# Strassen in the last projection of a decoder layer: two slabs of five instead of one of three

## The chip, the cores and the metric

The kernel runs on one core of a Trainium2 chip. The metric is the device time of one execution in microseconds (us), lower is better. Five engines run at once, each in its own program order, and wait for each other through semaphores: TensorE (PE in the profile; its weight loads are PEld), VectorE (DVE), ScalarE (ACT), GpSimd (POOL) and SyncE (SP), which issues the transfers from memory.

## The reference

A decoder layer on 256 tokens of width 2048, all float32: an input projection, two groups of mixing heads (RWKV-7 and differential attention), an output projection, a layer norm, a squared-ReLU MLP of width 8192, and a last layer norm. The change touches the MLP's second product alone:

```python
h = jnp.square(jax.nn.relu(x @ w_ff1[l])) @ w_ff2[l]      # hidden (256 x 8192) @ w_ff2 (8192 x 2048)
x = _layer_norm(DEEPNORM_ALPHA * x + h, ln2_gain[l], ln2_bias[l])
```

## The kernel before

**Float32 in three products.** TensorE multiplies rounded operands. So each operand is split: ScalarE copies it into a rounded tile (`whi` of a weight slab, `shi` of the hidden values) and VectorE subtracts that from the original, which gives the remainder (`wlo`, `slo`). A product is high x high + low x high + high x low: three matmuls of 128x512.

**Slabs.** `w_ff2` comes in 64 slabs of 1 MB (128 x 2048), numbered n = 0 to 63. Slabs 0 to 31 (first sweep) make the output columns 0 to 1023, slabs 32 to 63 (second sweep) the columns 1024 to 2047. A slab holds two blocks of 128 rows by 1024 columns, and goes with two blocks of 128 hidden values for two tiles of 128 tokens: as a 2x2 by 2x2 product of blocks, 8 products of blocks, 24 matmuls (`rows`). These are the plain slabs here.

**Strassen slabs.** For the slabs in `QUADS`, the same product is made of 7 products of blocks, 21 matmuls (`quad`): two of the blocks themselves, and five that use sums of blocks. The sums of weight blocks (`tsum`, four of 128x512) are made by VectorE in `quad_sums`, the sums of hidden blocks (`asum`) by GpSimd. ScalarE rounds both (`thi`, `ashi`, in `quad_sums_hi`), VectorE makes their remainders (`tlo`, `aslo`, in `quad_sums_lo`), and of the slab itself only three of the four blocks are rounded (`hi_own`, `lo_own`). Each of `tsum`, `thi`, `tlo`, `asum`, `ashi`, `aslo` exists once. Four of the seven products go to accumulators that stand to the end of the sweep; after the sweep's last Strassen slab, VectorE adds them into the residual in three parts (`shared_taken`).

**Order of the work.** Each engine's program is unrolled over n. `stage` has four buffers: the load of slab n waits until the remainder of slab n - 4 is made. `whi`, `wlo`, `shi`, `slo` have two buffers: what is made for slab n waits until TensorE has finished slab n - 2 (`s_used`). On VectorE, the step of slab n is, in this order: the remainders of the sums (`quad_sums_lo(n)`, Strassen slabs only), the hidden remainder (`split`), the weight remainder (`lo`, or `lo_own`), and then the sums for slab n + 2, if that is a Strassen slab (`quad_sums(n + 2)`). On ScalarE: the rounded hidden values, the rounded weights, then the rounded sums of slab n + 1, if that is a Strassen slab. In n = 33 to 36 VectorE also adds and measures a quarter of the first sweep's output (`add_and_measure`), and after its last sums GpSimd multiplies two quarters by the gain (line 2402).

**What TensorE waits for.** A plain slab starts when `shi`, `slo` and `whi` of it are there, and needs `wlo` after 8 of its 24 matmuls. A Strassen slab starts under the same conditions, needs `tlo` and `aslo` (`s_ql`) after 4 of its 21 matmuls, and `wlo` after 18.

Of the kernel before, what the change touches and what calls it, by code (L numbers as in the profile page):

```python
# [50 lines left out]
G_END = G_FF2 + DFF // P  # L51
NST, NHL = 4, 2

QUADS = (tuple(range(4, 29, 3)), tuple(range(38, 60, 3)))
QUAD = QUADS[0] + QUADS[1]


# [52 lines left out]
def build(nc, t):  # L110

    ctx = ExitStack()
    with ctx:
# [216 lines left out]
        def f(ap):  # L330
            return ap.bitcast(F32)
# [49 lines left out]
        def sweep(n):  # L381
            return n // (DFF // P // 2)
# [7 lines left out]
        def quad_no(n):  # L390
            return QUAD.index(n)

        def quads_to(h):
            return len(QUADS[0]) + h * len(QUADS[1])

        def rounded_count(n, i):
            return 2 * quad_no(n) + sweep(n) + i
# [35 lines left out]
        def tok(a):  # L433
            return slice(P * a, P * a + P)
# [94 lines left out]
        def _(pe):  # L529
# [668 lines left out]
            def quad(n):  # L1198

                g, h, b, k = G_FF2 + n, sweep(n), n % 2, quad_no(n)  # L1200
                w, first, end = g % NHL, n == QUADS[h][0], n == QUADS[h][-1]
                plain = {(a, kk): (shi[b][:, kk, tok(a)], slo[b][:, kk, tok(a)]) for a in range(TT_) for kk in range(2)}
# [31 lines left out]
            for n in range(LAST_PAIR):  # L1234
                h, local = sweep(n), n % (DFF // P // 2)
                if local == 0:
                    pe.wait_ge(s_sum, N_FF1 - 1 + h)
                    if h:
                        pe.wait_ge(s_pd, 8)
                if n in QUAD and n == QUADS[h][0]:  # L1240
                    if h:
# [39 lines left out]
        def _(act):  # L1281
            def A(out, in_, func, **kw):
                return act.activation(out, in_, func, **kw)  # L1283

            def hi(g, k0):

                act.wait_ge(s_stage[k0 % NST], (g - k0) * 4 + 16 * (k0 // NST + 1))
                if not (isinstance(g, int) and g < 2):
                    act.wait_ge(s_used, g - 1)
                A(whi[k0 % NHL][:, :], stage[k0 % NST][:, :], ACT.Copy).then_inc(s_hi, 1)  # L1290
# [8 lines left out]
            def split(src, g, n, h):  # L1299

                act.wait_ge(s_used, g - 1)
                A(shi[h][:, :, :], src, ACT.Copy).then_inc(s_ahi, 1)
# [346 lines left out]
            def hi_own(g):  # L1649

                act.wait_ge(s_stage[g % NST], 16 * (g // NST + 1))
                act.wait_ge(s_used, g - 1)
                A(whi[g % NHL][:, 512:SLAB], stage[g % NST][:, 512:SLAB], ACT.Copy).then_inc(s_hi, 1)

            def quad_sums_hi(n):

                k = quad_no(n)
                if k:
                    act.wait_ge(s_used, G_FF2 + QUAD[k - 1] + 1)
                act.wait_ge(s_qs, 3 * k + 3)  # L1660
                A(thi[:, :, :], tsum[:, :, :], ACT.Copy).then_inc(s_qh, 1)
                act.wait_ge(s_pl, 2 * NB + 3 * k + 3)
                A(ashi[:, :, :], asum[:, :, :], ACT.Copy).then_inc(s_qh, 1)

            def shared_copied(h):

                act.wait_ge(s_used, G_FF2 + QUADS[h][-1] + 1)
                act.wait_ge(s_ql, 2 * quads_to(h))
                A(tsum[:, 0, :], ps[:, shared_bank(h, 0), :], ACT.Copy).then_inc(s_qh, 1)

            for n in range(1, LAST_PAIR + 2):
                g, m = G_FF2 + n, n % (DFF // P // 2)
                if n <= 4:
                    act.wait_ge(s_ff, n + 1 if n < 4 else N_FF1)
                if n in QUAD:
                    split(hid[:, 2 * m:2 * m + 2, :], g, None, n % 2)
                    hi_own(g)
                elif n == LAST_PAIR + 1:
                    act.wait_ge(s_stage[g % NST], 16 * (g // NST + 1))
                    act.wait_ge(s_used, G_FF2 + QUAD[-1] + 1)  # L1680
                    A(whi_end[:, :], stage[g % NST][:, :], ACT.Copy).then_inc(s_hi, 1)
                    split(hid[:, 2 * m:2 * m + 2, :], g, None, n % 2)
                else:
                    split(hid[:, 2 * m:2 * m + 2, :], g, None, n % 2)
                    hi(g, g)
                if n + 1 in QUAD:
                    quad_sums_hi(n + 1)
                if n - 1 == QUADS[sweep(n)][-1]:
                    shared_copied(sweep(n))
# [10 lines left out]
        def _(dve):  # L1700
# [58 lines left out]
            n = 0  # L1759
# [333 lines left out]
            def split(src, n, h, used):  # L2093
                dve.wait_ge(s_ahi, n + 1)
                if used is not None:
                    dve.wait_ge(s_used, used)
                TTn(slo[h][:, :, :], src, f(shi[h][:, :, :]), ALU.subtract).then_inc(s_alo, 1)  # L2097
# [128 lines left out]
            def lo_own(g):  # L2226

                dve.wait_ge(s_hi, g + 1)
                TTn(wlo[g % NHL][:, 512:SLAB], stage[g % NST][:, 512:SLAB], f(whi[g % NHL][:, 512:SLAB]), ALU.subtract
                    ).then_inc(s_lo, 1)  # L2230

            def pair_of_hidden(n):
                m = n % (DFF // P // 2)
                return hid[:, 2 * m:2 * m + 2, :]
# [17 lines left out]
            def quad_sums_lo(n):  # L2252

                k = quad_no(n)
                if k:
                    dve.wait_ge(s_used, G_FF2 + QUAD[k - 1] + 1)
                dve.wait_ge(s_qh, rounded_count(n, 1))
                TTn(tlo[:, :, :], tsum[:, :, :], f(thi[:, :, :]), ALU.subtract).then_inc(s_ql, 1)
                dve.wait_ge(s_qh, rounded_count(n, 2))
                TTn(aslo[:, :, :], asum[:, :, :], f(ashi[:, :, :]), ALU.subtract).then_inc(s_ql, 1)  # L2260

            def shared_taken(h, part):

                top, right, bottom, corner = (xres[:, a, quarter(2 * h + q)] for a, q in ((0, 0), (0, 1), (1, 0), (1, 1)))
                copied, v, z = (tsum[:, i, :] for i in range(3))
                p1, p5, p7, p6 = (ps[:, shared_bank(h, i), :] for i in range(4))
                if part == 0:
                    dve.wait_ge(s_ql, 2 * quads_to(h))
                    dve.wait_ge(s_used, G_FF2 + QUADS[h][-1] + 1)
                    dve.wait_ge(s_qh, 2 * quads_to(h) + h + 1)  # L2270
                    STT(top, top, ALPHA, p1, ALU.mult, ALU.add).then_inc(s_pd, 1)
                    TTn(v, p6, copied, ALU.subtract).then_inc(s_pd, 1)
                    dve.wait_ge(s_pd, 8 * h + 2)
                    TTn(z, p7, v, ALU.add).then_inc(s_pd, 1)
                elif part == 1:
                    STT(right, right, ALPHA, v, ALU.mult, ALU.add).then_inc(s_pd, 1)
                    dve.wait_ge(s_pd, 8 * h + 3)
                    STT(corner, corner, ALPHA, z, ALU.mult, ALU.add).then_inc(s_pd, 1)
                    dve.wait_ge(s_pd, 8 * h + 4)
                    TTn(right, right, p5, ALU.add).then_inc(s_pd, 1)  # L2280
                else:
                    dve.wait_ge(s_pd, 8 * h + 5)
                    TTn(corner, corner, p5, ALU.add).then_inc(s_pd, 1)
                    STT(bottom, bottom, ALPHA, z, ALU.mult, ALU.subtract).then_inc(s_pd, 1)
                    dve.wait_ge(s_pd, 8 * h + 8)

            for n in range(1, LAST_PAIR + 2):
                g, after = G_FF2 + n, n - QUADS[sweep(n)][-1]
                if n in QUAD:
                    quad_sums_lo(n)  # L2290
                if n <= LAST_PAIR:
                    split(pair_of_hidden(n), n, n % 2, g - 1)
                if n in QUAD:
                    lo_own(g)
                elif n == LAST_PAIR + 1:
                    dve.wait_ge(s_hi, g + 1)
                    TTn(wlo_end[:, :], stage[g % NST][:, :], f(whi_end[:, :]), ALU.subtract).then_inc(s_lo, 1)
                    split(pair_of_hidden(n), n, n % 2, g - 1)
                    shared_taken(1, 2)
                else:  # L2300
                    lo(g, g)
                if n + 2 in QUAD:
                    quad_sums(n + 2)
                if 1 <= after < 4 and n != LAST_PAIR:
                    shared_taken(sweep(n), after - 1)
                if 1 <= n - DFF // P // 2 < 5:
                    add_and_measure(1, *FIRST_SWEEP[n - DFF // P // 2 - 1])
# [169 lines left out]
```

## Time and profile before

| | before |
|---|---|
| median of 3 runs | 1239.99 us (1238.23 to 1243.81) |
| the profiled execution: its own time | 1239.0 us |
| the profiled execution: span | 1237.2 us |
| granted TensorE clock over the span | 0.997 |
| PE, DVE, ACT, POOL busy, share of the span | 99%, 70%, 50%, 11% |
| last projection, first to last matmul of slab 0 to 61 | about 884.7 to 1210 us of the span |

The span runs from the first to the last instruction; the execution's own time is 1.8 us longer. Busy shares are averages over stages that differ. A busy PE is not PE at its peak, since matmuls overlap: the start-to-start distance of slabs tells more than the duration of one matmul.

### The profile page before, as it was taken

The page shows a single profiled execution, that of the slowest core. Times are in us where ns is not written, and L with a number is a line of the kernel's source. Part 1 is how long each engine was busy: PE and PEld are TensorE (multiplying, and loading weights), DVE is VectorE, ACT ScalarE, POOL GpSimd, SP SyncE. Part 2 cuts the span into 40 slices and gives each one's busy share as a digit, 9 for nine tenths or more (in the row PEclk, how much of TensorE's full clock was granted, in tenths as well). Part 3 has the DMA queues.
Part 4 walks back from the last instruction along what each step waited for, and adds up shares of the span by engine and source line. Part 5 has one row for each costly group of instructions (what it writes and reads, how often), then busy time and mean ns, then how long its engine had stood idle before and what let it go on. Part 6 is the DMA issues. An engine that isn't in the chain of part 4 may idle for free.

```text
span 1237.2 us, 22985 instructions
## 1 busy us (share of the span) xinstructions
PE 1219.4 (99%) x9585; PEld 1033.4 (84%) x9585; DVE 860.7 (70%) x909; ACT 619.4 (50%) x674; POOL 137.7 (11%) x94
## 2 busy tenths in 40 slices
PE   8999999999999999999999999999999999999997
PEld 8888888888779878888888888888888888888884
DVE  5688888475766375765554545555689998889987
ACT  5754455546566254453334343434455555565552
POOL 0022112000000000055000000000122221022220
PEclk9999999999999999999999999999999999999998
DMA  9454465332431156635555554545565555555541
GB/s 338 146 213 173 171 246 198 104 138 104 157 117 54 39 222 225 261 105 202 179 194 185 188 193 180 201 174 201 173 269 204 204 204 205 174 206 203 202 168 69
DMA packets 34206, 222.38 MB, mean 180 GB/s; under 512 B 4717, under 2 KB 5101, under 8 KB 8782
## 3 DMA queue, kind: packets, MB, share of 16 engines
q1 hardware_dynamic: 34126, 221.21, 50.0%
q8 instruction: 62, 1.02, 0.3%
q14 instruction: 18, 0.15, 0.0%
HBM read 219.10 MB, written 2.10 MB: 179 GB/s over the span
## 4 chain that ended last, share of the span: by engine, by line
PE 55%; DVE 1%; ACT 0%; issue 0%; DVEq 0%
PE ps L531 55%; DVE stats L2135 0%; DVE xres L2132 0%; DVE xres L2325 0%; DVE xres L2323 0%; DVE xres L2313 0%; ACT xres L1283 0%; DVE xres L2317 0%; DVE moments L2138 0%; PE ps L1175 0%; DVE moments L2145 0%; ACT moments L1283 0%; DVE shift_diag L2339 0%; DVE moments L2144 0%; DVEq L2125 0%
## 5 line engine op out<-in xcount | busy, mean ns | idle before, releaser
L1708 DVE TENSOR_TENSOR wlo<-stage,whi 128x2048 fp32r<-128x2048 f32 x166 | 387.0, 2331 | 244.5 <-ACT whi L1283 243.7
L531 PE MATMUL ps<-acts,whi 128*128 128x512 f32 (+1 forms) x1728 | 535.0, 392 | 3.2 <-DVE wlo L1735 1.9
L1283 ACT ACTIVATE whi<-stage 128x2048 fp32r<-128x2048 f32 (+2 forms) x196 | 361.8, 1847 | 303.0 <-PE ps L531 297.4
L531 PEld LDWEIGHTS ps<-acts,wlo 128*128 128x128 f32 x1680 | 316.1, 188 | 72.1
L531 PE MATMUL ps<-acts,wlo 128*128 128x256 f32 x1680 | 334.9, 278 | 0.0
L531 PEld LDWEIGHTS ps<-acts,whi 128*128 128x128 f32 x1728 | 264.4, 189 | 7.7 <-DVE wlo L1735 2.1
L531 PE MATMUL ps<-whi,shi 128*128 128x512 f32 x402 | 110.8, 389 | 0.0
L531 PE MATMUL ps<-wlo,shi 128*128 128x512 f32 x402 | 110.8, 389 | 0.0
L531 PE MATMUL ps<-whi,slo 128*128 128x512 f32 x402 | 110.8, 389 | 0.0
L1283 ACT ACTIVATE shi<-hid 128x512 fp32r<-128x512 f32 x64 | 40.5, 633 | 127.9 <-PE ps L531 127.9
L531 PEld LDWEIGHTS ps<-wlo,shi 128*128 128x128 f32 x402 | 75.5, 188 | 15.7
L531 PEld LDWEIGHTS ps<-whi,slo 128*128 128x128 f32 x402 | 75.5, 188 | 15.6
L531 PEld LDWEIGHTS ps<-whi,shi 128*128 128x128 f32 x402 | 75.4, 188 | 15.5
L2393 POOL TENSOR_TENSOR asum<-hid 128x256 f32<-128x256 f32 x17 | 20.7, 1219 | 542.7 <-DVE hid L2215 311.8
L531 PE MATMUL ps<-whi,acts 128*128 128x512 f32 (+1 forms) x192 | 53.3, 365 | 1.8 <-POOL acts L2373 0.9
L2097 DVE TENSOR_TENSOR slo<-hid,shi 128x512 fp32r<-128x512 f32 x64 | 46.6, 728 | 11.3 <-ACT shi L1283 11.3
L531 PE MATMUL ps<-whi,oshi 128*128 128x512 f32 x128 | 51.0, 398 | 1.1 <-ACT yf L1283 0.9
L531 PE MATMUL ps<-wlo,oshi 128*128 128x512 f32 x128 | 50.0, 390 | 0.0
L531 PE MATMUL ps<-whi,oslo 128*128 128x512 f32 x128 | 49.9, 390 | 0.0
L2373 POOL TENSOR_TENSOR acts<-x1f,acts 128x512 fp32r<-128x512 f32 x5 | 6.4, 1287 | 335.9 <-ACT acts L1283 335.9
L531 PEld LDWEIGHTS ps<-whi,acts 128*128 128x128 f32 x192 | 32.8, 189 | 9.6 <-issue 5.6
L1283 ACT ACTIVATE TM_TT<-ps 128x512 f32<-128x512 f32 x36 | 19.8, 596 | 41.9 <-PE ps L531 41.9
(290 smaller groups left out, 1394.5 us busy)
## 6 DMA issues: line engine op xcount, KB each, us to landing
stage<-w_ff SPq DMA_DIRECT2D x128, 1024.0 KB, 4.8
stage<-w_in SPq DMA_DIRECT2D x48, 1024.0 KB, 4.9
stage<-w_out SPq DMA_DIRECT2D x16, 1024.0 KB, 4.8
stage<-w_in SPq DMA_DIRECT2D x6, 512.0 KB, 9.4
xstage<-xT SPq DMA_DIRECT2D x4, 512.0 KB, 7.5
TM_TT<-eyes SPq DMA_DIRECT2D x4, 512.0 KB, 7.5
xres<-x SPq DMA_DIRECT2D x1, 2048.0 KB, 9.4
gain<-ln_gain SPq DMA_DIRECT2D x2, 1024.0 KB, 7.7
```

Source lines behind the costliest of these rows:

```text
L531: return pe.matmul(out, lhsT, rhs, start=start, stop=stop, skip_group_check=True)
L1283: return act.activation(out, in_, func, **kw)
L1708: TTn(wlo[k0 % NHL][:, :], stage[k0 % NST][:, :], f(whi[k0 % NHL][:, :]), ALU.subtract).then_inc(s_lo, 1)
L2097: TTn(slo[h][:, :, :], src, f(shi[h][:, :, :]), ALU.subtract).then_inc(s_alo, 1)
L2373: PT(actlo[:, ks, tok(a)], x1f[:, ks, tok(a)], f(acthi[:, ks, tok(a)]), ALU.subtract).then_inc(s_x1l, 1)
L2393: PT(asum[:, 0:2, :], x[:, 1:2, :].broadcast_to([P, 2, P]), x[:, 0::3, :], ALU.subtract).then_inc(s_pl, 1)
```

## The change

The Strassen slabs are no longer each third slab (4, 7, ..., 28 and 38, 41, ..., 59: 17 in all), but two of each five (11 in the first sweep, 10 in the second). Where two Strassen slabs lie two apart, ScalarE rounds the sums and VectorE makes their remainders one step later than before: in the step of the Strassen slab itself, behind the hidden values, instead of ahead of them.

```diff
-QUADS = (tuple(range(4, 29, 3)), tuple(range(38, 60, 3)))
+QUADS = ((4, 6, 9, 11, 14, 16, 19, 21, 24, 26, 28), (37, 39, 42, 44, 47, 49, 52, 54, 57, 59))
...
                 if n in QUAD:
                     split(hid[:, 2 * m:2 * m + 2, :], g, None, n % 2)
+                    if n - 2 in QUAD:
+                        quad_sums_hi(n)
                     hi_own(g)
...
-                if n + 1 in QUAD:
+                if n + 1 in QUAD and n - 1 not in QUAD:
                     quad_sums_hi(n + 1)
...
-                if n in QUAD:
+                if n in QUAD and n - 2 not in QUAD:
                     quad_sums_lo(n)
                 if n <= LAST_PAIR:
                     split(pair_of_hidden(n), n, n % 2, g - 1)
                 if n in QUAD:
+                    if n - 2 in QUAD:
+                        quad_sums_lo(n)
                     lo_own(g)
```

The two first hunks stand in ScalarE's program, the last in VectorE's. The bytes that are loaded stay the same.

## Rows read from the trace of the kernel before

**Rows 1.** The page: busy time of an engine, share of the span, instructions.

```profile
PE 1219.4 (99%) x9585; PEld 1033.4 (84%) x9585; DVE 860.7 (70%) x909; ACT 619.4 (50%) x674; POOL 137.7 (11%) x94
```

**Rows 2.** Windows: slabs 4 to 27, eight rounds of three; busy times, granted clock, DMA.

```profile
906.50:1031.62 125.12, 125.12 (x553) 103.66 (x552) 112.41 (x88) 74.64 (x64) 26.98 (x25) 1.00 0.59 214
```

**Rows 3.** Timeline of PE: starts of slabs 4, 5, 6 and 37 (start, length, operation).

```profile
906.50 0.62 PE L531 MATMUL ps<-whi,shi 128*128 128x512 f32 x2
...
911.26 1.07 PE L531 MATMUL ps<-whi,shi 128*128 128x512 f32 x4
...
916.70 1.07 PE L531 MATMUL ps<-whi,shi 128*128 128x512 f32 x4
...
1079.90 1.07 PE L531 MATMUL ps<-whi,shi 128*128 128x512 f32 x4
```

**Rows 4.** Timeline of DVE, steps of slabs 5 to 8; brackets: idle before, releaser.

```profile
907.36 0.69 DVE L2097 TENSOR_TENSOR slo<-hid,shi 128x512 fp32r<-128x512 f32 x1 [1.10 <-ACT shi L1283]
909.17 2.29 DVE L1708 TENSOR_TENSOR wlo<-stage,whi 128x2048 fp32r<-128x2048 f32 x1 [1.11 <-ACT whi L1283]
911.38 1.22 DVE L2246 TENSOR_TENSOR tsum<-stage 128x1024 f32<-128x1024 f32 x1
...
913.97 0.68 DVE L2097 TENSOR_TENSOR slo<-hid,shi 128x512 fp32r<-128x512 f32 x1
914.57 2.28 DVE L1708 TENSOR_TENSOR wlo<-stage,whi 128x2048 fp32r<-128x2048 f32 x1
916.77 2.28 DVE L2258 TENSOR_TENSOR tlo<-tsum,thi 128x2048 fp32r<-128x2048 f32 x1
918.97 0.68 DVE L2260 TENSOR_TENSOR aslo<-asum,ashi 128x512 fp32r<-128x512 f32 x1
919.57 0.68 DVE L2097 TENSOR_TENSOR slo<-hid,shi 128x512 fp32r<-128x512 f32 x1
920.18 2.29 DVE L2229 TENSOR_TENSOR wlo<-stage,whi 128x1536 fp32r<-128x1536 f32 x1
923.00 0.88 DVE L2097 TENSOR_TENSOR slo<-hid,shi 128x512 fp32r<-128x512 f32 x1 [0.54 <-ACT shi L1283]
```

**Rows 5.** Timeline of ACT: steps of slab 5, then the rounded sums of slab 7.

```profile
906.70 0.63 ACT L1283 ACTIVATE shi<-hid 128x512 fp32r<-128x512 f32 x1 [3.09 <-PE ps L531]
907.24 1.90 ACT L1283 ACTIVATE whi<-stage 128x2048 fp32r<-128x2048 f32 x1
...
914.14 1.92 ACT L1283 ACTIVATE thi<-tsum 128x2048 fp32r<-128x2048 f32 x1 [0.24 <-DVE tsum L2250]
915.97 0.61 ACT L1283 ACTIVATE ashi<-asum 128x512 fp32r<-128x512 f32 x1
```

**Rows 6.** Timeline of DVE at the start of the second sweep, slabs 35 to 37.

```profile
1066.25 2.29 DVE L1708 TENSOR_TENSOR wlo<-stage,whi 128x2048 fp32r<-128x2048 f32 x1 [1.11 <-ACT whi L1283]
1068.46 0.68 DVE L2132 TENSOR_TENSOR xres<-xres,ps 128x512 f32<-128x512 f32 x1
...
1073.90 1.22 DVE L2246 TENSOR_TENSOR tsum<-stage 128x1024 f32<-128x1024 f32 x1
...
1076.49 0.68 DVE L2132 TENSOR_TENSOR xres<-xres,ps 128x512 f32<-128x512 f32 x1
1077.20 0.69 DVE L2135 BATCH_NORM_STATS2 stats<-xres 128x6 f32<-128x512 f32 x1
1077.81 0.68 DVE L2097 TENSOR_TENSOR slo<-hid,shi 128x512 fp32r<-128x512 f32 x1
```

**Rows 7.** Timeline of POOL: sums of slab 7 and of slab 41, then the gain.

```profile
904.72 1.86 POOL L2395 TENSOR_TENSOR asum<-hid,asum 128x128 f32<-128x128 f32 x1
...
1083.57 2.79 POOL L2393 TENSOR_TENSOR asum<-hid 128x256 f32<-128x256 f32 x1 [50.76 <-DVE aslo L2260]
...
1180.34 5.06 POOL L2402 TENSOR_TENSOR xres<-xres,gain 128x512 f32<-128x512 f32 x2
```

**Rows 8.** Timeline of DVE beside the second and third of these.

```profile
1084.01 1.75 DVE L2229 TENSOR_TENSOR wlo<-stage,whi 128x1536 fp32r<-128x1536 f32 x1
...
1184.16 2.32 DVE L2246 TENSOR_TENSOR tsum<-stage 128x1024 f32<-128x1024 f32 x1
```

**Rows 9.** The page, DMA issues: count, size, median us from issue to landing.

```profile
stage<-w_ff SPq DMA_DIRECT2D x128, 1024.0 KB, 4.8
```

## The prediction

> **What bounds the kernel now.** I read the page first: TensorE is busy for 99% of the span, VectorE for 70% [rows 1]. The share of VectorE is an average, so I went to the last projection alone, by windows: over slabs 4 to 27, 125.12 us long, TensorE is busy for all 125.12 us at a granted clock of 1.00, and VectorE for 112.41 us, 90% [rows 2]. TensorE sets the time, and VectorE is close behind. The timeline of PE gives the real price of a slab, start to start: the Strassen slab 4 takes 911.26 - 906.50 = 4.76 us, the plain slab 5 takes 916.70 - 911.26 = 5.44 us [rows 3]. A round of three is 5.44 x 2 + 4.76 = 15.64 us, eight of them are the 125.12 us: no gap anywhere.
>
> The timeline of VectorE shows what little room it has: in a round it waits twice, for ScalarE's rounded tiles, and is otherwise back to back [rows 4]. Its prices, start to start [rows 4]: hidden remainder 0.60 us (913.97 to 914.57), weight remainder 2.20 (914.57 to 916.77), `tlo` 2.20, `aslo` 0.60, sums 2.59 (911.38 to 913.97), own remainder of a Strassen slab 2.29. A plain slab costs VectorE 2.8 us of 5.44. A Strassen slab costs it 2.20 + 0.60 + 0.61 + 2.29 + 2.59 = 8.29 us, while TensorE needs 4.76. So each Strassen slab is paid for with the room of its plain neighbours.
>
> **What the change takes away.** 21 Strassen slabs in place of 17: 4 x (5.44 - 4.76) = -2.72 us on TensorE. Nothing else can get faster. The work at both ends of the projection stays.
>
> **What it adds.** VectorE gets 4 x (8.29 - 2.80) = 22 us more work. In a round of five it has 3 x 2.80 + 2 x 8.29 = 24.98 us, against 3 x 5.44 + 2 x 4.76 = 25.84 us on TensorE: it still fits, at 97%. With tiles only two deep, the order decides. I follow the longest chain from one fixed point. Where Strassen slabs lie two apart, the rounded sums of the second wait for TensorE to finish the first (`thi` is in use till then). The trace shows the delay of such a step: slab 3 ends at 906.50, ScalarE starts 0.20 us later, its second operation 0.74 us later [rows 5], and VectorE takes that up at 909.17, 2.67 us after the end [rows 4]. `thi` has the size of that second operation (1.92 and 1.90 us [rows 5]), so `tlo` starts at E + 2.67, E being the end of the first of the pair.
>
> *A pair, then three steps to the next pair.* From E + 2.67 VectorE has, without a rest: `tlo` and `aslo` 2.80, own 2.29, plain step 0.60 + 2.21, sums 2.59, plain step 0.60 + 2.20, then the next first slab with 3.41 (`tlo`, `aslo`, hidden) and 2.29, sums 2.59, and the next plain step 0.60 + 2.29: 24.47 us, ready at E + 27.14. TensorE needs that last weight remainder 8 matmuls (5.44 / 3 = 1.81 us) into that plain slab, at E + 25.84 + 1.81 = E + 27.65. It holds with 0.51 us to spare, so these pairs cost nothing, eight of them (ending with the plain slabs 10, 15, 20, 25, 43, 48, 53, 58). Slab 5 has more room, since VectorE still waits there today (1.10 us [rows 4]).
>
> *24, 26, 28: two steps of two in a row.* Slab 28's sums stand behind slab 26's remainders. From E of slab 24: 2.67 + 2.80 + 2.29 + 2.59 + 0.60, so the weight remainder of slab 27 starts at E + 10.95 and ends at E + 13.24. TensorE is there at 5.44 + 4.76 = E + 10.20 and needs it at E + 12.01. **Stall 1.2 us.** Behind it come plain slabs and no sums, so it doesn't grow.
>
> *The second sweep starts at 37 instead of 38.* Sums and two quarters to add and measure now fall together ahead of it. From 1066.25 [rows 6], by the trace's own clock: remainder of slab 35 to 1068.46, sums 1071.05, a quarter (1076.49 to 1077.81, 1.32 us [rows 6]) 1072.37, slab 36's step 0.60 + 2.21 to 1075.18, a quarter 1076.50, `tlo`, `aslo`, hidden of slab 37 to 1079.91, own 1082.20, sums of 39 1084.79, hidden of 38 1085.39, weight remainder of 38 ends at 1087.68. TensorE reaches slab 37 at 1079.90 [rows 3] and wants that remainder at 1079.90 + 4.76 + 1.81 = 1086.47. **Stall 1.2 us**, 0.1 of it ahead of slab 37.
>
> *GpSimd's gain.* After its last sums GpSimd multiplies two quarters, 5.06 us together, and VectorE's first sum beside them takes 2.32 us instead of 1.22 [rows 4, 7, 8]. Today a wait swallows the 1.10 us. Now it falls behind slab 57, whose plain neighbour 58 has 0.51 us to spare. **Stall 0.6 us.** Bounds: nothing, if it meets other operations, and 2.53 - 0.51 = 2.0 us, if VectorE stands behind one whole multiplication; I take the row. By the Trainium skill (SBUF — State Buffer, Who interferes with whom), a VectorE operation with two inputs in SBUF and a GpSimd operation that reads SBUF shut each other out, the later one for the whole of the earlier: that rule gives the 2.0 us and a sum of +1.7 us. The row with its 1.10 us shows less than that.
>
> Costed at nothing: ScalarE (a Strassen slab of the new kind needs 0.20 + 0.54 + 1.83 + 0.6 + 1.5 = 4.7 us, an estimate from [rows 5] with the own tile at three quarters of 1.92, and has 5.44); the loads (they land 4.8 us after issue [rows 9]; the tightest, of the second slab of a pair, is issued with the weight remainder of the slab four before it and read 11 us later); GpSimd's sums (they start with the `aslo` ahead and take under 4 us, the rounded sums come more than 9 us later). The second slab's `s_ql` is ready at 2.67 + 2.20 + 0.69 = E + 5.56, and needed 4 matmuls into the slab, at 5.44 + 0.91 = E + 6.35: 0.79 us to spare. If that cover is gone, each 0.1 us costs 1.1 us over the 11 such slabs.
>
> **Sum.** -2.72 + 1.2 + 1.2 + 0.6 = +0.3 us. Against the profiled execution's 1239.0 us that is 1239.3 us; the median of the runs shown is 1.0 us above that execution.
>
> **Rivals.**
> *It is all hidden.* VectorE gives way somewhere (an own remainder takes 1.75 us where GpSimd is the one that waits, instead of 2.29 [rows 4, 7, 8]), and the stalls are halved or gone: -1.5 to -2.7 us, 1236.3 to 1237.5. For it: 97% is under 100%. Against it: two of the stalls are 1.2 us, more than two such savings. Chance 0.2.
> *VectorE and GpSimd in each pair become the bound; it ends slower.* One mechanism, in one place: in the step of the first Strassen slab of a pair, GpSimd's sums now meet VectorE's sums and remainders back to back, with no wait to absorb it. The chain above holds one such meeting for each Strassen slab (2.29 against 1.75). If they cost more, everything over 0.51 us in a pair is a stall of TensorE, eight times: one more stretched sum (1.10 us) gives 8 x 0.6 = +4.7, 1244 us; with the 0.19 us of the stretched hidden remainder (0.88 against 0.69 [rows 4]) twice, 8 x 0.97 = +7.8, 1247 us. It decides the sign of the result from 0.51 us in a pair, and makes it slower by 6.2 us from 1.25 us. For it: TensorE's wait would be new in a stage that has none. Against it: today the conflict costs about the same 0.54 us in every round. Chance 0.22. The skill's rule named above speaks for this rival; by whole operations it would come to its upper end.
> *The sums' rounding comes late* at the second slabs, past the 0.79 us: 0.3 us over is 11 x 0.3 = +3.3, 1242.5 us. Against it: ScalarE has nothing else ahead of it there. Chance 0.08.
> The forecast, three stalls that eat the gain (1238 to 1241): 0.5.
>
> **How the numbers follow.** Half a per cent, 6.2 us, is about what a measurement of this kernel can tell from no change. The gain on TensorE is bounded by 2.72 us, so faster by more than that bound is left to scatter, 0.02. Slower by over 6.2 us is the upper part of the second rival, 0.07. The rest, 0.91, is within. The range takes in the all-hidden case at 1236.3 and the lower half of the slower ones, to 1243.5.
>
> **What would show it.** Right: start to start 4.76 and 5.44 us unchanged; in the middle of both sweeps no gap on PE; gaps on PE ahead of or within slabs 27 and 37 to 38 of about 1.2 us each, put down to VectorE's `slo` or `wlo`, and one near 58; VectorE's waits for ScalarE in the projection fall from two a round to one per five slabs, ahead of `tlo`. Wrong: a gap at every plain slab behind a first Strassen slab (contention), at the second Strassen slabs behind `aslo` (rounding), or none at all; or a granted clock below 1.00 in the projection.

## The result, and the profile after

The changed kernel takes 1245.4 us (median of 22 runs, 1242.77 to 1252.57) against 1239.93 us before (22 runs): ratio 1.0043, 95% interval 1.0031 to 1.0055. It is slower by 5.5 us between the medians, outside the forecast's range and on its upper side.

The profiled execution of the changed kernel took 1252.57 us, more than most of its runs, and 8.2 us of that lie ahead of the change: slab 0 starts at 892.95 instead of 884.73. So I compare the stage itself, from the start of slab 0 to the start of slab 62: 325.73 us before, 330.74 us after, +5.01 us. That is nearly the whole difference of the medians.

The page, busy time of an engine, share of the span, instructions [rows 1]:

```profile
PE 1226.1 (98%) x9573; PEld 1033.7 (83%) x9573; DVE 886.0 (71%) x929; ACT 626.6 (50%) x682; POOL 176.8 (14%) x106
```

Windows of the changed kernel, slabs 4 to 27 [rows 2]:

```profile
914.72:1041.34 126.62, 125.34 (x547) 101.87 (x546) 123.28 (x98) 77.78 (x68) 44.87 (x30) 1.00 0.58 210
```

The same 24 slabs, with two more of them by Strassen, take 126.62 us instead of 125.12. VectorE is busy for 97% of it instead of 90%, and GpSimd for 44.87 us instead of 26.98. The granted clock stays at 1.00 (the 2.4 GHz level), so this is waiting, not a slower clock.

Where TensorE waits shows in the timeline of PE, at the starts of slabs 9, 10, 11, then 26, 27, 28, then 57, 58, 59 [rows 3]:

```profile
940.55 0.62 PE L531 MATMUL ps<-whi,shi 128*128 128x512 f32 x2
...
945.38 1.15 PE L531 MATMUL ps<-whi,shi 128*128 128x512 f32 x4
946.37 1.07 PE L531 MATMUL ps<-whi,slo 128*128 128x512 f32 x4
947.53 1.20 PE L531 MATMUL ps<-wlo,shi 128*128 128x512 f32 x4
...
951.32 0.61 PE L531 MATMUL ps<-whi,shi 128*128 128x512 f32 x2
...
1029.42 0.62 PE L531 MATMUL ps<-whi,shi 128*128 128x512 f32 x2
...
1035.39 1.17 PE L531 MATMUL ps<-whi,shi 128*128 128x512 f32 x4 [1.04 <-ACT shi L1283]
...
1041.34 0.62 PE L531 MATMUL ps<-whi,shi 128*128 128x512 f32 x2
...
1195.47 0.61 PE L531 MATMUL ps<-whi,shi 128*128 128x512 f32 x2
...
1202.10 1.17 PE L531 MATMUL ps<-whi,shi 128*128 128x512 f32 x4 [1.71 <-issue]
...
1208.05 0.62 PE L531 MATMUL ps<-whi,shi 128*128 128x512 f32 x2
```

The distance between starts tells how long a slab takes, since the end of a matmul is modelled: slab 10 takes 951.32 - 945.38 = 5.94 us instead of 5.44, and the largest part of the 0.5 us sits ahead of its first `wlo` (946.37 to 947.53 is 1.16 us for four matmuls that take 0.91 elsewhere). Slabs 26 and 27 take 5.97 and 5.95 us, slabs 57 and 58 take 6.63 and 5.95. The releaser that the profile prints ("ACT shi", "issue") is long done or unnamed there; by the order of the code it is `slo` of the next slab, which VectorE makes late: that of slab 58 starts at 1200.24 and takes 1.75 us (row below), to 1201.99, and slab 58 starts at 1202.10. In the same way slab 38 starts at 1095.59, just behind its hidden remainder (1094.81 + 0.69 = 1095.50).

The table gives, for each place, how much longer the slabs there take, start to start, than their kind took before (4.76 and 5.44 us); all in us:

| stall | forecast | changed kernel | GpSimd's sums cut (e1) | gain late (e2) | both (e3) |
|---|---|---|---|---|---|
| pairs: 9, 10, 19, 20, 43, 48, 53 | 0 | 1.92 | 0 | 1.86 | 0 |
| 26 and 27 | 1.2 | 1.72 | 0.87 | 1.72 | 0.90 |
| 36 to 38 | 1.2 | 1.69 | 0.76 | 1.69 | 0.74 |
| 57 and 58 | 0.6 | 2.38 | 0.91 | 0.29 | 0 |
| all stalls | 3.0 | 7.74 | 2.55 | 5.62 | 1.66 |
| stage, start of slab 0 to start of 62 | 326.0 | 330.74 | 325.55 | 328.62 | 324.66 |

(The parts can miss the sum by a few hundredths, since deviations under 0.04 us are in the sum alone.) The gain is there, 4 x 0.68 = 2.72 us; 7.74 us of new waits stand against it: +5.0 us.

Now VectorE and GpSimd, in the steps of slabs 4 to 7, and VectorE's own remainder of slab 9 to its weight remainder of slab 10 [rows 4, 7]. VectorE:

```profile
911.59 0.68 DVE L2099 TENSOR_TENSOR slo<-hid,shi 128x512 fp32r<-128x512 f32 x1
912.19 2.30 DVE L2231 TENSOR_TENSOR wlo<-stage,whi 128x1536 fp32r<-128x1536 f32 x1
914.41 1.48 DVE L2248 TENSOR_TENSOR tsum<-stage 128x1024 f32<-128x1024 f32 x1
915.92 0.83 DVE L2250 TENSOR_TENSOR tsum<-tsum,stage 128x512 f32<-128x512 f32 x1
916.79 0.69 DVE L2252 TENSOR_TENSOR tsum<-tsum,stage 128x512 f32<-128x512 f32 x1
917.40 0.68 DVE L2099 TENSOR_TENSOR slo<-hid,shi 128x512 fp32r<-128x512 f32 x1
...
922.21 2.29 DVE L2260 TENSOR_TENSOR tlo<-tsum,thi 128x2048 fp32r<-128x2048 f32 x1 [1.18 <-ACT thi L1283]
...
925.03 1.75 DVE L2231 TENSOR_TENSOR wlo<-stage,whi 128x1536 fp32r<-128x1536 f32 x1
926.69 1.23 DVE L2099 TENSOR_TENSOR slo<-hid,shi 128x512 fp32r<-128x512 f32 x1
927.85 2.55 DVE L1710 TENSOR_TENSOR wlo<-stage,whi 128x2048 fp32r<-128x2048 f32 x1
930.32 1.48 DVE L2248 TENSOR_TENSOR tsum<-stage 128x1024 f32<-128x1024 f32 x1
...
933.17 0.69 DVE L2099 TENSOR_TENSOR slo<-hid,shi 128x512 fp32r<-128x512 f32 x1
...
939.38 2.29 DVE L2231 TENSOR_TENSOR wlo<-stage,whi 128x1536 fp32r<-128x1536 f32 x1
941.59 1.48 DVE L2248 TENSOR_TENSOR tsum<-stage 128x1024 f32<-128x1024 f32 x1
...
944.59 0.69 DVE L2099 TENSOR_TENSOR slo<-hid,shi 128x512 fp32r<-128x512 f32 x1
945.19 2.29 DVE L1710 TENSOR_TENSOR wlo<-stage,whi 128x2048 fp32r<-128x2048 f32 x1
```

GpSimd, the sums of slabs 6 and 9:

```profile
911.75 1.12 POOL L2397 TENSOR_TENSOR asum<-hid 128x256 f32<-128x256 f32 x1 [12.35 <-DVE aslo L2262]
912.95 1.86 POOL L2399 TENSOR_TENSOR asum<-hid,asum 128x128 f32<-128x128 f32 x1
914.88 1.33 POOL L2401 TENSOR_TENSOR asum<-hid,asum 128x128 f32<-128x128 f32 x1
925.19 2.19 POOL L2397 TENSOR_TENSOR asum<-hid 128x256 f32<-128x256 f32 x1 [8.98 <-DVE aslo L2262]
...
928.33 2.39 POOL L2401 TENSOR_TENSOR asum<-hid,asum 128x128 f32<-128x128 f32 x1
```

Whoever starts first goes on, the other waits. At 912.19 VectorE meets a GpSimd operation that is running, and takes 2.30 us; at 925.03 it is first, takes 1.75 us, and GpSimd's operation takes 2.19 us instead of 1.12. What VectorE saves there it loses at once: 1.23 us instead of 0.69, then 2.55 instead of 2.29. By the Trainium skill (SBUF — State Buffer, Who interferes with whom) the later one of such a pair of operations waits until the earlier one is done, and the trace agrees within 0.13 us: 912.19 + 2.30 - 1.75 = 912.74 is where VectorE would have begun to run alone, and GpSimd's operation of 911.75 ends at 912.87. The 1.12 us of that operation hold a wait too: it started while VectorE's hidden remainder ran (from 911.59), and it ends 0.68 us behind the start of VectorE's next operation (912.19). The one of 2.19 us ends 0.69 us behind 926.69 in the same way. So its price without a meeting is nearer to 0.7 us, an estimate from these two.

### The profile page after: what moved, and what is told of

Same layout as the page of the kernel before. It is cut to its first block, busy times and chain, and to the rows that moved or that the text cites. A ratio compares the mean times of both kernels' runs of the same rounds, so it can differ in the third digit from the quotient of the medians.

```text
span 1250.5 us, 23009 instructions
## 1 busy us (share of the span) xinstructions
PE 1226.1 (98%) x9573; PEld 1033.7 (83%) x9573; DVE 886.0 (71%) x929; ACT 626.6 (50%) x682; POOL 176.8 (14%) x106
## 4 chain that ended last, share of the span: by engine, by line
PE 46%; DVE 8%; issue 2%; ACT 1%; DVEq 0%; ACTq 0%
PE ps L531 46%; DVE wlo L1710 2%; DVE tlo L2260 1%; DVE tsum L2248 1%; DVE slo L2099 1%; DVE wlo L2231 1%; DVE tsum L2250 0%; ACT thi L1283 0%; DVE aslo L2262 0%; DVE xres L2134 0%; DVE stats L2137 0%; DVE xres L2329 0%; DVE xres L2327 0%; ACT whi L1283 0%; DVE xres L2317 0%
## 5 line engine op out<-in xcount | busy, mean ns | idle before, releaser
L1710 DVE TENSOR_TENSOR wlo<-stage,whi 128x2048 fp32r<-128x2048 f32 x162 | 379.4, 2342 | 232.1 <-ACT whi L1283 231.3
L531 PE MATMUL ps<-whi,shi 128*128 128x512 f32 x378 | 105.4, 391 | 3.5 <-issue 2.5
L2397 POOL TENSOR_TENSOR asum<-hid 128x256 f32<-128x256 f32 x21 | 35.5, 1688 | 510.9 <-DVE hid L2217 311.7
L531 PE MATMUL ps<-wlo,shi 128*128 128x512 f32 x378 | 105.8, 392 | 0.4
L531 PE MATMUL ps<-whi,slo 128*128 128x512 f32 x378 | 104.8, 389 | 0.0
L531 PEld LDWEIGHTS ps<-whi,shi 128*128 128x128 f32 x378 | 70.4, 188 | 20.1 <-issue 4.2
L531 PEld LDWEIGHTS ps<-wlo,shi 128*128 128x128 f32 x378 | 70.2, 188 | 18.0 <-DVE wlo L1710 3.8
L531 PEld LDWEIGHTS ps<-whi,slo 128*128 128x128 f32 x378 | 71.0, 188 | 14.9
L2260 DVE TENSOR_TENSOR tlo<-tsum,thi 128x2048 fp32r<-128x2048 f32 x21 | 48.0, 2286 | 3.0 <-ACT thi L1283 3.0
L1283 ACT ACTIVATE thi<-tsum 128x2048 fp32r<-128x2048 f32 x21 | 40.1, 1908 | 6.1 <-DVE tsum L2252 6.1
```

Source lines behind the costliest of these rows:

```text
L531: return pe.matmul(out, lhsT, rhs, start=start, stop=stop, skip_group_check=True)
L1710: TTn(wlo[k0 % NHL][:, :], stage[k0 % NST][:, :], f(whi[k0 % NHL][:, :]), ALU.subtract).then_inc(s_lo, 1)
L2397: PT(asum[:, 0:2, :], x[:, 1:2, :].broadcast_to([P, 2, P]), x[:, 0::3, :], ALU.subtract).then_inc(s_pl, 1)
```

## The experiments

Ratios are to the kernel before, with 95% intervals; "stage" is slab 0 to slab 62, from one profile each.

**e1: GpSimd's sums cut to 4 columns after the first.** This leaves out most of the sums of hidden blocks.

```diff
-                PT(asum[:, 0:2, :], x[:, 1:2, :].broadcast_to([P, 2, P]), x[:, 0::3, :], ALU.subtract).then_inc(s_pl, 1)
+                c = P if k == 0 else 4
+                PT(asum[:, 0:2, 0:c], x[:, 1:2, 0:c].broadcast_to([P, 2, c]), x[:, 0::3, 0:c], ALU.subtract).then_inc(s_pl, 1)
```

(The two other sums likewise.)

> The changed kernel with GpSimd's sums of hidden blocks cut, after the first, from 128 columns to 4 (that part of the result is left out), everything else as it is. Theory (GpSimd's sums stretch VectorE's sums and remainders, and that is what the forecast undersized): the stage from slab 0 to slab 62 falls from 330.7 us to about 327.5 us: no stall at slabs 10, 20, 43, 48, 53, about 1.2 us at 26 and 27 together and 1.2 us at 36 to 38, and still 1 to 2 us at 57 and 58, where the gain runs. The first sum takes 1.22 us again. Rival (VectorE's order and its waits for ScalarE are late by themselves): 330.7 us as now, the same stalls at the same slabs. Second rival (the gain's multiplications alone make the difference): everything but 57 and 58 stays.

Measured: 1240.01 us, ratio 1.0000 (0.9986 to 1.0014), stage 325.55 us. The pairs no longer stall at all, 57 and 58 fall to 0.91 us. The first sum takes 1.22 us again. That confirms the theory, though not its sizes: the stage falls 2 us further than expected, and all three places come out under what was expected of them. For the two at 1.2 us (measured 0.87 and 0.76) the working had a contended 2.29 us for each own remainder, which now takes 1.75. The stalls do not belong to VectorE's order alone, as the first rival had it, nor to the gain alone. Cutting the sums could also help by another way, if ScalarE had waited for them; in the changed kernel it does not: GpSimd's sums of slab 6 end at 916.21 (914.88 + 1.33), and ScalarE takes them up at 922.02, right behind `thi`. ScalarE of the changed kernel:

```profile
920.21 1.90 ACT L1283 ACTIVATE thi<-tsum 128x2048 fp32r<-128x2048 f32 x1
922.02 0.61 ACT L1283 ACTIVATE ashi<-asum 128x512 fp32r<-128x512 f32 x1
```

**e2: the gain later.**

```diff
-            pool.wait_ge(s_alo, DFF // P // 2 + 6)
+            pool.wait_ge(s_alo, LAST_PAIR - 1)
```

> The changed kernel with GpSimd's two multiplications by the gain moved behind VectorE's hidden remainder of slab 60 (it waits for 61 of them instead of 38). Theory: the stalls at 57 and 58 fall from 2.4 us to about the 0.3 to 0.5 us of the other pairs, the stage to 328.8 us, all other stalls stay. Rival (57 and 58 are late by their own sums): 330.7 us, no change.

Measured: 1242.36 us, 1.0013 (1.0003 to 1.0023), stage 328.62 us. 57 and 58 fall from 2.38 to 0.29 us, all else stays. In the changed kernel the two multiplications (3.42 us together) stand beside the third sum of slab 59 and the hidden remainder behind it. VectorE of the changed kernel:

```profile
1198.65 1.67 DVE L2252 TENSOR_TENSOR tsum<-tsum,stage 128x512 f32<-128x512 f32 x1
1200.24 1.75 DVE L2099 TENSOR_TENSOR slo<-hid,shi 128x512 fp32r<-128x512 f32 x1
```

GpSimd of the changed kernel:

```profile
1198.03 3.42 POOL L2406 TENSOR_TENSOR xres<-xres,gain 128x512 f32<-128x512 f32 x2
```

Both take 0.69 us elsewhere: 0.98 + 1.06 = 2.04 us longer, where the forecast took the 1.10 us of its row.

**e3: both.** The two edits above, in one kernel.

> Both edits together: GpSimd's sums cut to 4 columns after the first, and the gain moved behind slab 60. Theory: what is left is the chain that the forecast worked out without more contention than before: 325.7 - 2.7 + 1.2 + 1.2 = about 325.4 us for the stage, a little under before, stalls at 26 and 27 and at 36 to 38 alone; the time within 1 us of the kernel before. Rival (order and waits): 328.8 us or more, slower than before by 3 us or more.

Measured: 1238.92 us, 0.9981 (0.9965 to 0.9997), stage 324.66 us, 1.1 us under before and 0.7 us under what was expected. What remains are the two places that the forecast named, 0.90 and 0.74 us. The groups by line show where VectorE's time had gone, mean ns and count over the stage. First the changed kernel:

```profile
L2099 DVE TENSOR_TENSOR slo<-hid,shi 128x512 fp32r<-128x512 f32 x62 | 47.3, 763 | 2.4 <-ACT shi L1283 2.3
L2231 DVE TENSOR_TENSOR wlo<-stage,whi 128x1536 fp32r<-128x1536 f32 x21 | 42.2, 2009 | 0.0
L2248 DVE TENSOR_TENSOR tsum<-stage 128x1024 f32<-128x1024 f32 x21 | 30.9, 1470 | 0.0
L2250 DVE TENSOR_TENSOR tsum<-tsum,stage 128x512 f32<-128x512 f32 x21 | 16.1, 767 | 0.7
```

Then e3:

```profile
L2260 DVE TENSOR_TENSOR tlo<-tsum,thi 128x2048 fp32r<-128x2048 f32 x21 | 48.0, 2287 | 10.8 <-ACT thi L1283 10.8
L2099 DVE TENSOR_TENSOR slo<-hid,shi 128x512 fp32r<-128x512 f32 x62 | 42.5, 686 | 6.5 <-ACT shi L1283 6.5
L2231 DVE TENSOR_TENSOR wlo<-stage,whi 128x1536 fp32r<-128x1536 f32 x21 | 36.8, 1752 | 0.0
L2248 DVE TENSOR_TENSOR tsum<-stage 128x1024 f32<-128x1024 f32 x21 | 25.5, 1216 | 0.0
L2250 DVE TENSOR_TENSOR tsum<-tsum,stage 128x512 f32<-128x512 f32 x21 | 14.5, 692 | 0.7
```

Over the four groups without `tlo` VectorE is 136.5 - 119.3 = 17.2 us shorter with the same work, 0.8 us a Strassen slab, and it waits for ScalarE's `thi` again (10.8 us).

**e4: the order of before, with the 21 slabs.** The four edits of the change other than the list of slabs are undone.

```diff
                 if n in QUAD:
                     split(hid[:, 2 * m:2 * m + 2, :], g, None, n % 2)
-                    if n - 2 in QUAD:
-                        quad_sums_hi(n)
                     hi_own(g)
...
-                if n + 1 in QUAD and n - 1 not in QUAD:
+                if n + 1 in QUAD:
                     quad_sums_hi(n + 1)
...
-                if n in QUAD and n - 2 not in QUAD:
+                if n in QUAD:
                     quad_sums_lo(n)
...
-                    if n - 2 in QUAD:
-                        quad_sums_lo(n)
                     lo_own(g)
```

> The changed kernel with the 21 Strassen slabs, but the order of before on ScalarE and VectorE (the sums are rounded a step ahead and their remainders made ahead of the hidden remainder everywhere). Theory: VectorE has the same work at the same contention, so the stage stays within 1 us of 330.7 us. Rival (the new order is what delays VectorE, since the sums' remainders stand behind the hidden values): the stalls within pairs fall and the stage comes to 328 us or less; or, if the new order is what the pairs need, it rises by 0.5 us a pair, to 335 us.

Measured: 1245.4 us, 1.0041 (1.0028 to 1.0055), stage 332.2 us, 1.5 us above the changed kernel. That is more than the 1 us expected: every pair now stalls by 0.4 to 0.5 us, most of it ahead of its second slab. VectorE waits for `thi` with the hidden remainder of that slab behind it, so TensorE can't start the slab. VectorE of e4 in the step of slab 6, with its hidden remainder last (to 916.25):

```profile
912.75 2.29 DVE L2258 TENSOR_TENSOR tlo<-tsum,thi 128x2048 fp32r<-128x2048 f32 x1 [1.41 <-ACT thi L1283]
914.96 0.68 DVE L2260 TENSOR_TENSOR aslo<-asum,ashi 128x512 fp32r<-128x512 f32 x1
915.57 0.68 DVE L2097 TENSOR_TENSOR slo<-hid,shi 128x512 fp32r<-128x512 f32 x1
```

The start of slab 6 on PE of e4:

```profile
916.35 0.70 PE L531 MATMUL ps<-whi,shi 128*128 128x512 f32 x2 [0.21 <-issue]
```

So the moved step is the better order for pairs by the stage of one profile each; the total time doesn't resolve it (1.0041 and 1.0043).

**e5: 19 slabs, without 28 and 37.**

```diff
-QUADS = ((4, 6, 9, 11, 14, 16, 19, 21, 24, 26, 28), (37, 39, 42, 44, 47, 49, 52, 54, 57, 59))
+QUADS = ((4, 6, 9, 11, 14, 16, 19, 21, 24, 26), (39, 42, 44, 47, 49, 52, 54, 57, 59))
```

> The changed kernel without the Strassen slabs 28 and 37: 19 of them, the pairs from 4 to 26 and from 39 to 59 as they are (39 alone at the front). Theory (a step of two behind a step of two, and sums that fall together with the two quarters to add and measure, cost more than a Strassen slab gives): TensorE has 2 x 0.68 us more than in the changed kernel, the stalls at 26 and 27 (1.7 us) and at 36 to 38 (1.7 us) are gone, those of the pairs and of 57 and 58 stay; stage about 328.7 us against 330.7 and 325.7 before. Rival (the stalls belong to the number of sums, not to their places): 330 us or more, the stalls turn up elsewhere.

Measured: 1243.94 us, 1.0024 (1.0009 to 1.0038), stage 329.90 us. The stalls at 26, 27 and 36 to 38 are gone, as expected. The stage is 1.2 us above what was expected, through 57 and 58, which now cost 3.8 us instead of 2.4. So the rival holds in part: some of the stalls turned up elsewhere, and the stage is 0.1 us short of its 330. As I read it, a stall at one pair is room for the next: slab 10 is 0.5 us longer, so TensorE reaches slab 15 that much later, and in the changed kernel 10 and 20 stall while 15 and 25 don't; in this kernel 53 doesn't stall, and the next pair, with the gain, pays. No run tests that by itself.

**e6: the steps 2, 3, 3.**

```diff
-QUADS = ((4, 6, 9, 11, 14, 16, 19, 21, 24, 26, 28), (37, 39, 42, 44, 47, 49, 52, 54, 57, 59))
+QUADS = ((4, 6, 9, 12, 14, 17, 20, 22, 25, 28), (38, 40, 43, 46, 48, 51, 54, 56, 59))
```

> The changed kernel with the steps 2, 3, 3 instead of 2, 3: Strassen slabs 4, 6, 9, 12, 14, 17, 20, 22, 25, 28 and 38, 40, 43, 46, 48, 51, 54, 56, 59, 19 in all. Theory: the second step of three gives VectorE back what GpSimd takes in the pair, so no stall or at most 0.5 us at the start of the second sweep; the stage falls by 2 x 0.68 us to 324.4 to 324.9 us, the time to about 1 us under before (ratio 0.999). Rival (any pair stalls whatever comes behind): 0.3 to 0.5 us for each of six pairs, the stage at 326 to 327 us, slower than before.

Measured: 1239.99 us, 0.9999 (0.9984 to 1.0015), stage 326.07 us: no pair in the middle of a sweep stalls, but 39 does, at the start of the second, by 0.43 us, and 57 and 58 by 1.27 us together. The stage is 1.2 us over the expected range and inside the rival's, but not by the rival's stalls. The expectation that the step of three swallows the gain fell: the two sums of slab 59 beside it take 1.67 us each, in the step of slab 57. VectorE of e6:

```profile
1183.59 1.48 DVE L2248 TENSOR_TENSOR tsum<-stage 128x1024 f32<-128x1024 f32 x1
1185.11 1.67 DVE L2250 TENSOR_TENSOR tsum<-tsum,stage 128x512 f32<-128x512 f32 x1
1186.81 1.67 DVE L2252 TENSOR_TENSOR tsum<-tsum,stage 128x512 f32<-128x512 f32 x1
```

GpSimd of e6:

```profile
1183.95 3.98 POOL L2406 TENSOR_TENSOR xres<-xres,gain 128x512 f32<-128x512 f32 x2
```

**e7: a control, the kernel before with GpSimd's sums cut as in e1.**

> The kernel before with GpSimd's sums cut to 4 columns after the first (that part of the result is left out): a control. Theory: in the kernel before the contention falls into VectorE's waits, so the stage stays at 325.7 us and the time within 1 us of before; VectorE's waits for ScalarE grow by about 0.7 us a round. Rival (cutting GpSimd's work speeds the kernel up by itself): the stage falls by 2 us or more.

Measured: 1240.18 us, 1.0004 (0.9988 to 1.0020), stage 325.73 us, no stall. VectorE's waits for ScalarE's `shi` and `whi` grow from 34.5 to 45.7 us over the stage, 0.66 us for each of 17 rounds, as expected. In the kernel before, the contention falls into VectorE's waits and costs nothing.

**e8: e6 with the gain late, as in e2.**

> The steps 2, 3, 3 of 19 Strassen slabs, and the gain moved behind slab 60. Theory: behind 56 comes a step of three, which swallows the gain as before, so this is the same as without the move, stage 324.4 to 324.9 us. Rival (the gain costs wherever it falls): 0.5 to 2 us less than without the move.

Measured: 1238.84 us, 0.9983 (0.9968 to 0.9997), stage 324.75 us, the one stall left 0.38 us at 39. The rival was right here: the gain costs 1.3 us of the stage where e6 has it. This version computes all, and it is 1.15 us under before between the medians; the interval only just excludes a ratio of 1. In the stage, one profile each, it is 0.98 us under before, of the 1.36 us that two more Strassen slabs can give.

## Why the prediction was wrong

The forecast was +0.3 us, the stage gave +5.0. The three stalls that it named are where it put them, and all three are too small; a fourth, in the pairs, it put at nothing. What was missing: 1.9 us in the pairs, 0.5 at 26 and 27, 0.5 at 36 to 38, 1.8 at 57 and 58.

**Held.** 4.76 and 5.44 us a slab, so -2.72 us. The granted clock stayed. No wait at the second slabs for `s_ql`. ScalarE and the loads are hidden. Slabs 26 and 27, 36 to 38, 57 and 58 stall, each because VectorE's hidden or weight remainder is late.

**Failed: "It holds with 0.51 us to spare, so these pairs cost nothing".** The chain had one meeting with GpSimd for each Strassen slab, in the own remainder (2.29 us), and all else at its price from a round in which VectorE still waited. Now the sums of a pair's second slab stand right behind the first slab's own remainder, and no wait of VectorE lets GpSimd finish in between, so GpSimd's later operations meet the sums too. GpSimd's sums, put at under 4 us, take 5.53 us beside the second slab (925.19 to 930.72). Measured in the rows above: sums of a second slab 914.41 to 917.40, 2.99 us instead of 2.59 (3.00 for slab 11, 941.59 to 944.59); own, hidden and weight remainder of slabs 6 and 7, 925.03 to 930.32, 5.29 us instead of 2.29 + 0.60 + 2.21 = 5.10; the next sums 2.85 (930.32 to 933.17). That is 0.40 + 0.19 + 0.26 = 0.85 us more than the chain had, against 0.51 us to spare. The end of the chain agrees: slab 4 ends at 914.72 + 4.76 = 919.48, the chain's E, and the weight remainder of slab 10 at 945.19 + 2.29 = 947.48, E + 28.00 instead of E + 27.14. (The chain's start is 0.06 us late as well. Against that, the chain took the length of the own remainder, 2.29 us, for its price start to start, which is 2.21 for slab 9.) So a pair is late by some tenths, and slab 10 lost 0.50 us. e1 and e3 show the cause: with the sums cut, no pair stalls. This was the mechanism of the second rival (0.22), but not at its size: it had 8 x 0.6 us in the pairs, and they cost 1.92 us, since 15 and 25 don't stall and 43, 48 and 53 stall by 0.3 us at most. That the total comes near its 1244 us is luck; the rest came from the other three places.

**Mis-sized: 26 and 27 (1.2, measured 1.72) and 36 to 38 (1.2, measured 1.69).** In e3, with the sums cut, they are 0.90 and 0.74, so the meetings with GpSimd's sums cost 0.82 and 0.95 us there, where the chain had counted one, 2.29 - 1.75 = 0.54. That is 0.28 and 0.41 of the missing 0.5 us each, by the same cause; no run shows what makes the rest.

**Mis-sized: the gain (0.6, measured 2.38).** The row of before, 1.10 us, was one operation beside the tail of the multiplications (1184.16, and they end at 1180.34 + 5.06 = 1185.40). Back to back, VectorE meets both and is 2.04 us longer. The 0.51 us of spare time that were to take up part of it were not there either: 57 and 58 stall by 0.29 us without the gain (e2). So the gain cost 2.09 us, against 0.6 by the row. The rule of the Trainium skill that the prediction set beside the row (SBUF — State Buffer, Who interferes with whom), with its 2.0 us, came closer.

**Range.** It ended at 1243.5 us, under both figures worked out for the contention rival (1244 and 1247 us). The result, 1245.4 us, lies between those two.

Left open: e3's stage is 1.1 us under before, its ratio says 2.4 us; the interval (0.9965 to 0.9997) takes in both, and I take the rest for scatter without having shown it. That VectorE and GpSimd shut each other out operation by operation is read from starts and ends; no run here moved a single pair of operations against each other.

## What to carry to other kernels

The price of an operation that was measured while its engine still waited now and then holds only as long as those waits are there: two engines that get in each other's way hide it in the waits. Before filling an engine from 90 to 97%, add its contended price for every operation that the other engine can now meet, and take the upper bound where the row shows only the edge of a meeting. And look for the other engine's work that has no date (here two multiplications that could wait: in e8 GpSimd stands idle for 11.5 us ahead of them): moving that alone gave 2.1 us of the stage in e2, where the four more Strassen slabs are worth 2.72.

## What the hardware showed that I had not expected

Contention between VectorE and GpSimd is not a slowdown of both. Who starts first runs at its own price (own remainder 1.75 us at 925.03); the other is longer by about what was left of the first (own remainder 2.30 us at 912.19, GpSimd's sum 2.19 us at 925.19, 0.69 of them behind VectorE's operation). What that costs depends on what VectorE has behind it: GpSimd's sums cost the stage nothing in the kernel before (e7, 325.73 us with and without) and 4.0 us in the changed one (e2 against e3, 328.62 and 324.66 us).
